# One decoder block: a seventh gate/up buffer, token buffers on partition halves, filler matmuls and an earlier routing tail

## The diff under test

Expert weights: `GU_RING = 7` gives gate and up a seventh slot in `work`, where the first half of `w_out` lay. It is filled once all `w_out` matmuls are done. From then on the gate and up matrices of expert e+1 are requested ahead of the down matrix of expert e; down keeps six slots. The rows of `w_down` are dealt to the partitions in pairs, so each partition reads one piece of 8 KB rather than two of 4 KB; gate and up are then read by the matmul with every second column. Tokens: four buffers become three and one for the extra blocks; two share a column range, one on partitions 0 to 63, one on 64 to 127. Routing: the residual of half of tile 3 is moved ahead of the routing of tile 2, the row numbers of three tiles are formed ahead of the routing of tile 3, and the subtraction of 1 is put into a constant. TensorE: `keep_busy` adds matmuls with the identity, whose results are not used, around the end of routing and between the searches for row numbers. Each adds 256 or 512 columns.

The diff, with the parts that only follow from these left out:

```diff
...
     RING = 6
+    GU_RING = 7
     TAPS_BY = (8, 11, 14, 18, 22, 27, 31)
...
     OOB = 2 * S * 2
-    XG = 4
+    XG = 3
     YB = 3
...
-        xg = work[:, 0:XG * D].rearrange("p (b k n) -> p b k n", b=XG, k=KC)
-        o = [XG * D]
+        xg = work[:, GU_W:GU_W + 2 * D].rearrange("p (b k n) -> p b k n", b=2, k=KC)
+        o = [GU_W + 2 * D]
...
+        def tokens_at(b):
...
+            return xg[SLOTS * (b % 2):SLOTS * (b % 2) + SLOTS, b // 2]
+        xg_x = tokens_at(XG)
...
+        def gate_up_at(s):
...
+            return ring[:, s * SLOT_W:s * SLOT_W + GU_W] if s < RING else work[:, 0:GU_W]
...
         picks = rt(T * P, F16).rearrange("p (b t n) -> p b t n", b=2, t=T)
-        xg_x = rt(D).rearrange("p (k n) -> p k n", k=KC)
         xt_x = rt(KC * SLOTS).rearrange("p (k n) -> p k n", k=KC)
-        gate_act_x, hid_x, hid_t_x = rt(P), rt(P), rt(P)
+        gate_act_x, hid_x, hid_t_x = ones[:], rt(P), logits[:].rearrange("p t n -> p (t n)")[:, 0:P]
         y_exp_x = rt(HALF)
         gt2_exp = rt(HALF)
-        picks_x = rt(T * P // 2, F16).rearrange("p (t n) -> p t n", t=T)
+        picks_x = w_router[:].rearrange("p k n -> p (k n)")[:, 0:T * P // 2].bitcast(F16).rearrange("p (t n) -> p t n", t=T)
         assert o[0] <= 12288
...
         acc = ring_at(T * 2 * D, T * D).rearrange("p (t n) -> p t n", t=T)
-        gfin = ring_at(T * 3 * D, D)
+        gfin = ring_at(4 * SLOT_W, D)
...
         wout_in = sem("wout_in")
-        gate_up_in = [sem(f"gate_up_in{r}") for r in range(RING)]
+        gate_up_in = [sem(f"gate_up_in{r}") for r in range(GU_RING)]
         down_in = [sem(f"down_in{r}") for r in range(RING)]
...
         up_dram = w_up.rearrange("l e (p k) f -> (l e) p (k f)", k=KC)
-        down_dram = w_down.rearrange("l e (c p) n -> (l e) p c n", p=P)
+        down_dram = w_down.rearrange("l e (p c) n -> (l e) p (c n)", c=FC)
...
-        def load_gate_up(eng, e, slot, done):
-            base = ring[:, slot * SLOT_W:(slot + 1) * SLOT_W]
+        def load_gate_up(eng, e):
+            base, done = gate_up_at(e % GU_RING), gate_up_in[e % GU_RING]
             eng.dma_start(base[:, 0:GU_W // 2], gate_dram[e]).then_inc(done, 16)
...
-        def load_down(eng, e, slot, done):
+        def load_down(eng, e):
+            slot, done = e % RING, down_in[e % RING]
             base = ring[:, slot * SLOT_W:(slot + 1) * SLOT_W]
-            eng.dma_start(base[:, GU_W:SLOT_W].rearrange("p (c n) -> p c n", c=FC),
-                          down_dram[e]).then_inc(done, 16)
+            eng.dma_start(base[:, GU_W:SLOT_W], down_dram[e]).then_inc(done, 16)
...
-            load_gate_up(eng, e, e % RING, gate_up_in[e % RING])
-            load_down(eng, e, e % RING, down_in[e % RING])
+            load_gate_up(eng, e)
+            load_down(eng, e)
...
             load_expert(sp, 4)
+            sp.wait_ge(mix_done, 2 * T)
+            load_gate_up(sp, RING)
             sp.wait_ge(xn2_turned, T)
...
-            def reload(e, slot, old):
...
-                sp.wait_ge(gate_up_done, old + 1)
-                sp.wait_ge(step_passed, old + 1)
-                load_gate_up(sp, e, slot, gate_up_in[slot])
+            for e in range(RING, NE):
+                old = e - RING
+                if e + 1 < NE:
+                    sp.wait_ge(gate_up_done, old + 1)
+                    sp.wait_ge(step_passed, old + 1)
+                    load_gate_up(sp, e + 1)
                 sp.wait_ge(down_done, old + 1)
-                load_down(sp, e, slot, down_in[slot])
...
-            for e in range(RING, NE):
-                reload(e, e % RING, e - RING)
...
-            sp.wait_ge(down_done, NE - NE % RING - RING + 3)
+                load_down(sp, e)
...
+            sp.wait_ge(step_passed, NE - GU_RING + 1)
             sp.dma_start(gfin, g_final.rearrange("(o d) -> o d", o=1).to_broadcast([P, D])
...
                         link(pool.iota(spread[:, c4, :, lo:hi], pattern=[[1, 4], [16, hi - lo]],
-                                       base=16 * (lo - c4 + turn) + 4 * c4, channel_multiplier=0))
+                                       base=16 * (lo - c4 + turn) + 4 * c4 + 1, channel_multiplier=0))
             link(pool.tensor_copy(slot_iota[:], slot_i))
...
                 pool.indirect_dma_start(
-                    xg[0:SLOTS, b].rearrange("p k n -> p (k n)"), None, xn_rows,
+                    tokens_at(b).rearrange("p k n -> p (k n)"), None, xn_rows,
                     bass.IndirectOffsetOnAxis(row_idx[0:SLOTS, r, 0:1], 0),
...
                 gather(e, e % XG, e % ROWS, e >= XG)
-            link(pool.memset(xg_x, 0.0))
             pool.sem_inc(ov_free, 1)
...
                     pool.indirect_dma_start(
-                        xg_x[0:SLOTS].rearrange("p k n -> p (k n)"), None, xn_rows,
+                        xg_x.rearrange("p k n -> p (k n)"), None, xn_rows,
                         bass.IndirectOffsetOnAxis(row_idx_x[0:SLOTS, 0:1], 0),
...
-            def residual(t):
-                for h in range(2):
+            def residual(t, halves=(0, 1)):
+                for h in halves:
                     bank = 2 * (t % 2) + h
...
+            residual(0)
+            residual(1)
             dve.wait_ge(router_bias, 1)
             link(dve.tensor_tensor(b_router[:], b_router[:], ps[:, 6, 0:NR], ALU.add))
-            residual(0)
-            residual(1)
+            def row_values(t0, t1):
...
+                wide = slot_iota[:, 0:NE].unsqueeze(1).to_broadcast([P, t1 - t0, NE])
+                link(dve.tensor_tensor(hot1[:, t0:t1], wide, expert_k[:, 1, t0:t1].unsqueeze(2).to_broadcast([P, t1 - t0, NE]),
+                                       ALU.is_equal))
+                link(dve.scalar_tensor_tensor(row_vals[:, t0:t1, :, 1], hot1[:, t0:t1], float(S), row_vals[:, t0:t1, :, 0],
+                                              ALU.mult, ALU.add))
...
             dve.wait_ge(conv_out, CT)
...
             x2_turned_in(2)
+            residual(3, (0,))
             route_tile(2)
-            residual(3)
+            residual(3, (1,))
             x2_turned_in(3)
+            dve.wait_ge(rows_from, 1)
+            dve.memset(place[:, :, NE:NE + 1], 0.0)
+            row_values(0, T - 1)
             route_tile(3)
             dve.sem_inc(diff_ready, T)
...
-            wide = slot_iota[:, 0:NE].unsqueeze(1).to_broadcast([P, T, NE])
-            link(dve.tensor_tensor(hot1, wide, expert_k[:, 1, :].unsqueeze(2).to_broadcast([P, T, NE]), ALU.is_equal))
...
-            dve.wait_ge(rows_from, 1)
-            dve.scalar_tensor_tensor(row_vals[:, :, :, 1], hot1, float(S), row_vals[:, :, :, 0], ALU.mult, ALU.add
-                                     ).then_inc(dve_order, 1)
-            done[0] += 1
-            link(dve.memset(place[:, :, NE:NE + 1], 0.0))
+            row_values(T - 1, T)
...
                                           ALU.add, ALU.mult))
-            link(dve.tensor_scalar(place, place, -1.0, None, ALU.add))
...
+            def keep_busy(n, cols):
...
+                for _ in range(n):
+                    pe.matmul(ps[:, 1, 0:cols], ident[:], x_sb[:, 0, 0:cols], start=True, stop=True)
...
             pe.wait_ge(wout_in, 16)
...
             count(1)
+            pe.wait_ge(x2_ready, 6)
+            keep_busy(1, HALF)
             turn_x2(3)
             count(2)
+            keep_busy(1, HALF // 2)
             route(3)
...
             last.then_inc(gt2_spread, 1)
+            keep_busy(2, HALF)
             count(3)
+            keep_busy(1, HALF)
...
-            def turn(src, bank, got):
+            def turn(b, bank, got):
+                part = slice(SLOTS * (b % 2), SLOTS * (b % 2) + SLOTS)
                 pe.sem_inc(passed_on, 1)
                 for k in range(KC):
-                    last = pe.transpose(ps[:, bank, k * SLOTS:(k + 1) * SLOTS], src[0:SLOTS, k, :],
-                                        ident[0:SLOTS, 0:SLOTS])
+                    last = pe.transpose(ps[:, bank, k * SLOTS:(k + 1) * SLOTS], tokens_at(b)[:, k, :],
+                                        ident[part, part])
                 last.then_inc(got, 1)
...
             def gate_up(src, bank, slot, got):
-                w = ring[:, slot * SLOT_W:slot * SLOT_W + GU_W].rearrange("p (g k f) -> p g k f", g=2, k=KC)
+                w = gate_up_at(slot).rearrange("p (g k f j) -> p g k j f", g=2, k=KC, j=FC)
                 for k in range(KC):
...
                         last = pe.matmul(ps[SLOTS * j:SLOTS * (j + 1), bank, 0:2 * P].rearrange(
-                            "p (g f) -> p g f", g=2), src[:, k, :], w[:, :, k, j * P:(j + 1) * P],
+                            "p (g f) -> p g f", g=2), src[:, k, :], w[:, :, k, j, :],
                             start=(k == 0), stop=(k == KC - 1), skip_group_check=True)
...
-            def step(e, b2, slot, bg, tokens, first, y_free, find, nxt):
+            def step(e, b2, slot, gu_slot, bg, tokens, first, y_free, find, nxt):
...
```

(14 more changed lines are left out.)

## The computation

```python
x = x + gt1[:, None, :] * mix                      # mix = concat(branches) @ w_out
h = modulate(rms_norm(x, g_ffn[l]), sh2, sc2)
...
grp = jnp.argmax(coarse_p, axis=-1)                # one of 4 groups
top_v, top_i = lax.top_k(fine_p, TOP_K_INNER)      # 2 of the 8 experts in the group
...
for e in range(N_EXPERTS):                         # 32 experts
    hid = jax.nn.silu(t @ w_gate[e]) * (t @ w_up[e])   # w_gate, w_up: 1024 x 256
    y = y + gates[:, e:e + 1] * (hid @ w_down[e])      # w_down: 256 x 1024
...
return rms_norm(x, g_final)
```

## Where the time went without the edit

| what | value |
| --- | --- |
| median of three runs | 545.47 us |
| the profiled execution's own time | 546.75 us |
| its span | 545.0 us |
| PE busy | 449.0 us (82%) |
| DVE busy | 238.8 us (44%) |
| ACT busy | 189.8 us (35%) |
| POOL busy | 147.8 us (27%) |
| mean granted TensorE clock | 0.921 of full |
| DMA, whole span | 159.70 MB, mean 293 GB/s |

### Profiler output for the unedited kernel

The page is one execution under the profiler, slowest core; times in us unless marked ns, Lnnn a source line. Parts: engine busy times, 40 slices in busy tenths (PEclk is TensorE's granted clock), DMA queues, the critical chain, the costliest instruction groups (busy, mean ns, idle before and its releaser), DMA issues. The chain is left out here.

```text
span 545.0 us, 7277 instructions
## 1 busy us (share of the span) xinstructions
PE 449.0 (82%) x2479; PEld 233.3 (43%) x2479; DVE 238.8 (44%) x484; ACT 189.8 (35%) x417; POOL 147.8 (27%) x130
## 2 busy tenths in 40 slices
PE   0869999899998989974899998189999999787800
PEld 0324444444334434653556544145555555454400
DVE  2220999999987412556222222012232233110247
ACT  6121433845403305343524423124444444243022
POOL 7000666799000000022213322103222223121100
PEclk9969999999999999995699999599999999798965
DMA  8999954469029950002889999999999999999375
GB/s 325 422 393 387 373 176 154 161 231 361 26 94 415 416 231 40 38 38 71 311 324 352 367 393 396 394 375 359 378 382 381 369 398 378 389 400 415 136 270 200
DMA packets 39291, 159.70 MB, mean 293 GB/s; under 512 B 6836, under 2 KB 8372, under 8 KB 27966
## 3 DMA queue, kind: packets, MB, share of 16 engines
q1 hardware_dynamic: 30048, 147.33, 70.5%
q0 software_dynamic: 5408, 8.43, 4.7%
q10 hardware_dynamic: 3774, 3.14, 1.7%
HBM read 154.94 MB, written 12.85 MB: 308 GB/s over the span
## 5 line engine op out<-in xcount | busy, mean ns | idle before, releaser
L1435 PE MATMUL ps<-ring,work 128*64 128x256 f32 x1056 | 133.2, 408 | 11.0 <-DMA ring<-in_w_up 8.3
L770 ACT ACTIVATE work<-ps,mod_col,a_col 128x64 f32<-128x64 f32 x256 | 79.3, 415 | 99.1 <-PE ps L1427 99.0
L1435 PEld LDWEIGHTS ps<-ring,work 128*64 128x64 f32 x1056 | 81.2, 147 | 50.9 <-issue 15.8
L1246 PE MATMUL ps<-ring 128*128 128x512 f32 x192 | 86.2, 609 | 1.7 <-DMA ring<-in_w_in 1.7
L876 DVE SCALAR_TENSOR_TENSOR ps<-ring,conv_c,ps 128x512 f32<-128x512 f32 x116 | 80.6, 749 | 1.2
L518 POOL TENSOR_TENSOR ring<-ring 128x2048 f32<-128x2048 f32 x14 | 64.3, 4593 | 56.9 <-ACT ring L658 55.6
L1079 DVE TENSOR_TENSOR work<-work,ps 128x128 f32<-128x128 f32 x33 | 9.5, 289 | 150.0 <-ACT work L776 150.0
L555 POOL DMA_INDIRECT y_rows<-work x32 | 33.4, 1043 | 151.1 <-DVE work L1088 144.1
L1447 PE MATMUL ps<-ring,work 128*64 128x512 f32 x264 | 63.8, 593 | 2.3 <-DVE work L1083 1.2
L1338 PE MATMUL ps<-work 128*128 128x512 f32 x128 | 57.4, 598 | 2.3 <-DVE x_sb L994 1.8
L1246 PEld LDWEIGHTS ps<-ring 128*128 128x128 f32 x192 | 37.1, 195 | 50.1 <-issue 45.9
(11 more groups left out here) (195 smaller groups left out, 344.5 us busy)
## 6 DMA issues: line engine op xcount, KB each, us to landing
ring<-in_w_gate SPq DMA_DIRECT2D x32, 1024.0 KB, 20.2
ring<-in_w_up SPq DMA_DIRECT2D x32, 1024.0 KB, 22.6
ring<-in_w_down SPq DMA_DIRECT2D x32, 1024.0 KB, 21.4
ring<-in_w_ada SPq DMA_DIRECT2D x24, 1024.0 KB, 10.1
ring<-in_w_in SPq DMA_DIRECT2D x4, 2048.0 KB, 20.4
work<-in_w_out SPq DMA_DIRECT2D x1, 4096.0 KB, 15.8
ring<-y_rows SPq DMA_DIRECT2D x8, 512.0 KB, 8.0
x_sb<-in_x SPq DMA_DIRECT2D x4, 512.0 KB, 7.2
```

What stands on the lines that cost most here:

```text
L770: last = act.activation(dst[:, k, :], ps[:, bank, k * SLOTS:(k + 1) * SLOTS], ACT.Identity, bias=mod_col[:, 0, k:k + 1], scale=a2_col[:, k ...
L1246: last = pe.matmul(ps[:, bank, :], w[:, k, part], h_t[:, k, :], start=(k == 0), stop=(k == KC - 1))
L1435: last = pe.matmul(ps[SLOTS * j:SLOTS * (j + 1), bank, 0:2 * P].rearrange("p (g f) -> p g f", g=2), src[:, k, :], w[:, :, k, j * P:(j + 1) ...
```

## Forecast, written ahead of the run

The prediction took the kernel to be bound by the weight loads from 260 us on. Its terms, 5.4 + 4.5 + 1 + 2.5 + 1.5 = 14.9 us saved, gave 531 us, with 8 chances in 10 for 521 to 540 us.

## Measured

Change in run time: -2.5%.

| what | before | after |
| --- | --- | --- |
| median of four runs | 545.64 us | 530.98 us |
| range of the runs | 544.59 to 547.68 us | 529.92 to 533.0 us |
| span of the profiled execution | 545.0 us | 528.1 us |
| mean granted TensorE clock | 0.921 | 0.949 |
| mean DMA rate over the span | 293 GB/s | 302 GB/s |

The ratio of the times is 0.9747, with a 95% interval of 0.97 to 0.9795. The two profiled executions lie 16.9 us apart by span, the medians 14.7 us: the profile before is of an execution of 546.75 us, a little above the median, and the profile after is of the fastest one.

What follows compares the result with a forecast made beforehand.

Steps and rivals of the forecast that it cites:

- Bytes in the idle stretch: Between 250 and 260 us, where the DMA engines lie idle, the seventh slot loads 2.1 MB: 5.4 us at 388 GB/s.
- An earlier end of that stretch: Routing ends earlier by parts that sum to 5.0 us; 4.5 us counted, as the early load shares DMA with a row store.
- (a): Tile 3's residual, done at 241.60 us, loses the two instructions of its first half: 1.4 us.
- (b): The router's matmuls, 3.15 us at the low clock, should take half: 1.6 us saved.
- (c): In routing, the moved row numbers and the dropped subtraction give some 0.8 us.
- (e): One gather fewer ahead of the load of expert 5 gives about 1.2 us.
- A warm start of the experts: First gate/up, 6.13 us against 3.67 at full clock, starts warm and frees the first slots sooner: 1 us of DMA idle time.
- Less work behind the last bytes: At the end, with gate and up an expert ahead, only a down matrix is behind the last bytes: 2.5 us.
- Longer pieces for the down matrices: In the down loads, longer pieces may help the DMA rate; counted as 1.5 us.
- The strongest way to end slower: Gate/up reading every second column takes twice 3.67 us, adding 117 us over 32 steps: about 630 us; slower, chance 0.04.

## Review

### Why the prediction came out right, and where it did not

The kernel went from 545.64 to 530.98 us; 531 us were forecast. **The main cause is that the weight loads, which set the end, have less to carry behind an idle stretch that also ends sooner.** The kernel was bound from about 260 us on by 3.15 MB of weights an expert, with about 0.3 MB of token rows beside them, at some 385 GB/s. The number that shows it: with the same kernel but the seventh buffer filled only behind the load of expert 5, 2.1 MB later, the time was 536.65 us, 5.7 us more, where 2.1 MB at 388 GB/s are 5.4 us; in the traces the last up matrix came 4.7 us later. And with 5.8 us taken from TensorE's matmuls (gate and up read with adjacent columns again, 3.67 instead of 3.85 us a step, and down in pieces of 4 KB again) nothing was gained, 532.25 us; the spare time came back as waits for weights, 6.5 us against 0.8. Even if the old pieces cost the forecast 1.5 us, some 4 us would have shown.

In the traces the last up matrix lets its matmul start at 491.84 us instead of 508.03, 16.2 us earlier. The parts, forecast and found:

- **Bytes in the idle stretch.** Forecast 5.4 us. Undone alone, with the seventh buffer filled behind the load of expert 5, it cost 5.7 us by the medians. That this meets 5.4 so closely is in part luck: in the traces the last up matrix came 4.7 us later, and 1.6 us more went to a last gate/up at the low clock (5.45 us against 3.85), which the forecast has no term for.
- **An earlier end of that stretch.** Forecast 4.5 us; expert 5 is requested 4.9 us earlier (255.87 against 260.81 us). The size was right, its parts were not. (a) The residual of tile 3 ends 3.7 us earlier, not 1.4. The prediction missed that the residuals of tiles 0 and 1 moved ahead of the router's bias: TensorE had waited 1.8 us for them in the `w_out` matmuls, and no longer does. (b) The router's matmuls took 1.95 us rather than 3.15, 1.2 us for the 1.6 forecast, and they took 1.95 us without the filler matmuls too; the fillers were not the reason. (c) The row numbers and the subtraction give 0.5 us, not 0.8 (from the end of the router's matmuls to the start of the search for row numbers 4.0 us without fillers, 4.5 before). (d) Not foreseen at all: two fillers, started at 243.40 us and slowed by half clock, held the last count from 244.93 to 246.98 us. By luck (a) made up for (d). (e) One gather fewer ahead of the request was forecast at 1.2 us; in the kernel with the buffer changes alone the request came 1.7 us earlier. The kernel with the routing changes alone had it 3.0 us earlier, and 1.7 + 3.0 = 4.7 us of the 4.9.
- **A warm start of the experts.** Forecast 1 us of DMA idle time, found more. In the 21 us behind the request for expert 5 the DMA carried 346 GB/s instead of 316, which is 0.63 MB, 1.6 us. The fillers are not the only way to it: with the buffer changes alone, and no filler, the second gate/up ran at full clock (3.67 us) and the rate there was 344 GB/s, while the kernel after without its fillers took 6.09 and 6.38 us for the first two and carried 294 GB/s. A second share was not in the sum: while one expert with more than 64 tokens ran its extra block, no slot came free for 20 us and the loads ran dry for a moment. In the same 20 us behind it, 355 to 375 us, the rate rose from 363 to 381 GB/s, 0.9 us. Without the fillers TensorE came to that block 4.5 us later in the profiled execution, 5.5 us of DMA time were lost there, and the median was 535.64 us. A third of that delay was a break inside a group of matmuls that other traces show too, so not all of it is the price of the fillers.
- **Less work behind the last bytes.** Forecast 2.5 us. Behind the last up matrix one more down matrix is now loaded, 1.05 MB, 2.7 us at 388 GB/s. By the traces the DMA moved 1.46 MB behind the start of the last gate/up (169 GB/s over 8.66 us), where in the kernel before it moved 0.56 MB (56 GB/s over 9.97 us); 0.9 MB more are 2.3 us. No run undid this order by itself, so it is argued from these bytes and the order of the requests.
- **Longer pieces for the down matrices.** Forecast 1.5 us. This step stays open. With the old pieces and the old column order the ratio to the kernel before was 0.9744 against 0.9747, but the median was 532.25 us against 530.98 and the last up matrix came 1.3 us later in the trace. By the pages the packets of the queue that carries the weights (72.3% of 528.1 us after, 70.5% of 545.0 us before) took 381.1 to 383.0 us in the four traces with pieces of 8 KB, and 382.5 to 384.2 us in the four with pieces of 4 KB, for the same 147.33 MB. That leans to a gain of about a microsecond and doesn't show it. The Trainium skill, "DMA: Bandwidth & Descriptors" (Specifications), asks for transfers of 512 B or more for the full rate; pieces of 4 and of 8 KB both meet that, and the runs agree, with 384 and 385 GB/s.

The routing part alone, on the kernel before, was worth 5.8 us (539.54 us against 545.34 us), the buffers alone 7.8 us (537.53 us).

With the bytes of the idle stretch at 388 GB/s the sum is 5.4 + 4.9 + 1.6 + 0.9 + 2.7 = 15.5 us of the 16.2 us in the traces; what is left leaves room for longer pieces. The forecast of 14.9 us, and so 531 us, owes part of its closeness to chance. Idle DMA time shrank by 1.5 us more than forecast (1.6 + 0.9 against 1), the 1.5 us for longer pieces are not shown, the parts of the earlier request were wrong one by one and right in sum, and the medians lie 14.7 us apart where the spans of the traces lie 16.9 us apart.

The strongest way to end slower, that every second column would slow gate/up to twice its 3.67 us and the kernel to 630 us, did not happen. The step rose to 3.85 us, 5%. The Trainium skill, "SBUF — State Buffer" (Door 1: The DMA port swizzle), asks for at least two hits in each line of 16 bytes for the full rate, and gives four float32 elements as how far one can stride for free. A stride of two stayed cheap here, but it was not free: 379 ns became 388 ns in the median of a matmul, and the step took 0.18 us more. The measurement decides. The loss is hidden behind the loads, with 0.8 us to spare.

### What to carry to other kernels

When a stream of loads sets the end and it stands idle earlier, the first thing to look for is memory that has become free before the idle stretch ends: each byte requested there is worth its full time (2.1 MB, 5.7 us), while time taken from an engine that runs beside the stream may be worth nothing (5.8 us less matmul time, no gain). Look for places where the buffers fill up and the stream runs dry; there a late engine does cost load time (5.5 us of it in one trace). Filler matmuls that hold up the clock should not stand in the queue in front of a short instruction that something waits for, but in this kernel taking two of them away left the rest to run at half clock in the trace, and the median was 4.6 us longer, though two of the six runs were as fast as with them.

### What the runs showed of the hardware

- One idle gap more or less changed the granted clock behind it. With the two fillers ahead of the last count taken out TensorE idled for 2.05 us there, the clock was 0.52 between 250 and 255 us (1.2 GHz being 0.50), and eight filler passes took 4.84 us. With the two in place TensorE worked without that gap, the clock was 0.59 between 245 and 250 us and 1.00 (2.4 GHz) between 250 and 255 us, and the eight passes took 3.25 us. There is one trace of each. The Trainium skill, "TensorE: Matmul & The Clock Gate" (What's actually happening), says that the throttled state is the default and that activity releases it; the traces agree, with 0.59 and then 1.00 behind work without a gap.
- The six runs of the kernel without those two fillers fell into two groups 5 us apart, 530.46 and 530.9 us against 535.31 to 536.44 us, with mean clocks of 0.946 to 0.948 and 0.936 to 0.940. The kernel before did the same: of eleven runs timed beside it six took 542.7 to 544.7 us at 0.925 to 0.931 and four 549.54 to 549.78 us at 0.919 to 0.922. So two such groups come without any filler too, and a difference of 5 us between two single runs of these kernels says little. The trace without the two fillers shows one way in which such a gap can come from a little lost time on TensorE: step 0 was 2.2 us late, and the loads ran dry behind the extra block (shares of 0.64 and 0.47 in two windows of 5 us). No execution of the quicker group was traced, so that the groups differ by just this is argued, not shown.
- A gather of up to 64 rows issued while the weight queues were full, for the extra block, was used 6.4 us after its issue in the kernel before (342.96 to 349.36 us) and 6.6 us in the kernel after (335.04 to 341.60 us); TensorE idled for 7.5 and 7.7 us there. The first gather in the idle stretch was used 3.4 us after its issue (253.73 to 257.17 us in the kernel before).
